# Head norms ahead of a step's blocks, an earlier scan, and difference-attention norms beside their own projections

### Which function is being tuned?

```python
def rms_norm(x, g):
    xf = x.astype(jnp.float32)
    y = xf * lax.rsqrt(jnp.mean(xf * xf, axis=-1, keepdims=True) + RMS_EPS)
    return (y * g.astype(jnp.float32)).astype(x.dtype)

def diff_attention_mixer(h, w_in, q_g, k_g, ...):
    proj = h @ w_in
    q, k, v = jnp.split(proj, 3, axis=-1)
    q = rms_norm(q.reshape(b, s, N_DIFF_HEADS, 2, HEAD_DIM), q_g).transpose(3, 0, 2, 1, 4)
    k = rms_norm(k.reshape(b, s, N_DIFF_HEADS, 2, HEAD_DIM), k_g).transpose(3, 0, 2, 1, 4)
    ...

# neighbourhood attention: rms_norm of its query and key heads, and of the retention's output
# memory: k = rms_norm(rms_norm(mem, g) @ w_kv keys, k_g)
# S5: lax.associative_scan over the 256 tokens of a complex state
```

### What does the change do?

In the head norm's generators ACT now yields behind the root of the unit before, and DVE at the end of a step, so on these two engines a step's norm work stands ahead of the step's blocks. PE's generator (`head_means`) is not touched: there the step's blocks still come first, then the mean of unit t and the spread of unit t - 1. The difference attention's query projection joins the interleaved blocks: two blocks come first, and then unit c of the queries and keys is squared as soon as chunk c is drained. The memory's norms get other counts. The scan's generators start one block earlier, and one block more lies in its steps. The memory's row statistics are taken in two pieces ahead of the scan.

```diff
-        norm_c[0]["after"], norm_c[NH // 2]["after"] = c_q, c_k
+        for c in range(NH // 2):
+            norm_c[c]["chunk"], norm_c[NH // 2 + c]["chunk"] = (c_q, c), (c_k, c)
...
-        S5_FILL = [1] * 28 + [0, 0, 1, 0]
+        S5_FILL = [1] * 29 + [0, 1, 0]
+        C_FILL = [2] * 15 + [1] * 3
+        MEM_FILL = [2, 2, 1, 1, 1, 1]
...
 # PE, ahead of the scan
-            next(items)
             pe.wait_ge(cols_copied, 3)
             s5_turn(0)
             next(items)
...
 # memory's norms, on PE, ACT and DVE
-                      [2, 2, 2, 2])
+                      MEM_FILL)
...
 # difference attention, PE (ACT and DVE alike)
-            dense(c_q, TURN_MIX[1])
-            blocks = join(block_steps(c_k), block_steps(c_v))
-            alternate(head_means(norm_c), blocks, [2] * 8 + [1] * 4)
+            blocks = join(block_steps(c_q, TURN_MIX[1]), block_steps(c_k), block_steps(c_v))
+            for _ in range(2):
+                next(blocks)
+            alternate(head_means(norm_c), blocks, C_FILL)
             pe.wait_ge(normed, norm_c[-1]["n"] + 1)
-            alternate(attend(dif), blocks, [1] * 12)
+            alternate(attend(dif), blocks, [1] * 13)
...
 # ACT, head_roots
+                        if "chunk" in u:
+                            await_chunk(act, *u["chunk"])
...
                         act.activation(score[:, n % 2, :], u["x"].rearrange("p a t -> p (a t)"), ACT.Square)\
                             .then_inc(sq_ready, 1)
-                    yield
                     if 0 <= t - 1 < len(part):
...
                             .then_inc(hroot_ready, 1)
+                    yield
...
 # ACT, ahead of the scan
             s5_trig(0)
-            next(items)
             s5_turned(0)
             next(items)
...
 # DVE, head_norm
                 for t in range(len(part) + 2):
-                    yield
                     if 0 <= t - 1 < len(part):
...
                     if t < 2:
+                        yield
                         continue
...
+                    yield
...
 # DVE, small numbers ahead of the scan
                 dve.tensor_scalar(V(3), V(3), -0.5, None, ALU.max).then_inc(s5_frac0, 1)
+                dve.wait_ge(mem_landed, 16)
+                row_stats(hs, 0)
                 yield
...
-                dve.wait_ge(mem_landed, 16)
-                rms_rows(RMS_MEM, hs)
+                row_stats(hs, 1)
+                chain.settle()
+                mean_of_squares(False)
+                yield
+                row_scale(RMS_MEM)
+                scale_rows(hs)
...
 # DVE, ahead of the scan
             next(items)
-            next(items)
             alternate(s5_steps(), items, S5_FILL)
```

More of the change, by code:

```diff
@@ L1579, in _ @@
             turn_out(TURN_MIX[1], G_MIX + 16)
[L1580 to L1583, removed]
+            blocks = join(block_steps(c_q, dqT), block_steps(c_k, dkT), block_steps(c_v))
+            for _ in range(2):
+                next(blocks)
+            alternate(head_roots(norm_c), blocks, C_FILL)
+            alternate(attend(dif), blocks, [1] * 13)
             act.wait_ge(o_used, dif[-1]["group"] + 1)
@@ L1594, in _, with row_stats, mean_of_squares @@
             chain = Chain(dve, dve_step)
[L1596 to L1605, removed]
+            def row_stats(src, m):
+                for k in range(4):
+                    chain.add(dve.bn_stats(stats[:, m, 6 * k:6 * k + 6], src[:, m, k * COLS:(k + 1) * COLS]))
+            def mean_of_squares(centred):
                 for m in range(MT):
@@ L1616, in mean_squares, with row_scale @@
                     dve.tensor_tensor(mean_sq[:, :], mean_sq[:, :], var, ALU.add).then_inc(ms_ready, 1)
+            def row_scale(call):
                 dve.wait_ge(root_ready, call + 1)
@@ L1619, in mean_squares, with scale_rows @@
                 dve.wait_ge(rstd_ready, call + 1)
-            def rms_rows(call, src):
-                mean_squares(call, src, False)
+            def scale_rows(src):
                 for k in range(2):
@@ L1627, in rms_rows, with mean_squares @@
                         .then_inc(scaled[0], 1)
+            def mean_squares(call, src, centred):
+                if call in STATS_IN_DRAIN:
+                    dve.wait_ge(stats_ready, (D // COLS) * (STATS_IN_DRAIN.index(call) + 1))
+                else:
+                    for m in range(MT):
+                        row_stats(src, m)
+                    chain.settle()
+                mean_of_squares(centred)
+                row_scale(call)
+            def rms_rows(call, src):
+                mean_squares(call, src, False)
+                scale_rows(src)
             def layer_norm(call, l):
@@ L2193, in _ @@
             chain.settle()
[L2194 to L2197, removed]
+            blocks = join(keep_steps(c_q, dqT), keep_steps(c_k, dkT), keep_steps(c_v, dv))
+            for _ in range(2):
+                next(blocks)
+            alternate(head_norm(norm_c), blocks, C_FILL)
+            alternate(attend(dif), blocks, [1] * 13)
             dve.wait_ge(o_used, dif[-1]["group"] + 1)
```

### Where does the old version spend its time?

One profiled execution on the slowest core, in us unless ns is written; L12 is line 12 of the kernel. 1 busy time (PEld: TensorE's weight loads), 2 busy tenths in 40 slices (PEclk: granted clock), 3 DMA queues, 4 the chain that ended last, 5 costly groups with the idle time before them and its releaser, 6 DMA issues.

```text
span 3918.9 us, 48013 instructions
## 1 busy us (share of the span) xinstructions
PE 3661.4 (93%) x20215; PEld 3142.7 (80%) x20215; DVE 2190.3 (56%) x2825; ACT 1653.7 (42%) x2254; POOL 240.1 (6%) x232
## 2 busy tenths in 40 slices
PE   7878799999997999998999999999998899999999
PEld 7766688998986887877888888888777678888887
DVE  5887624565656545556555555554565565555454
ACT  4334323655643433544444434443333344344343
POOL 3552000000010020000000000000000000000000
PEclk9999879999998999999999999999998899999999
DMA  7324446555554664454656656655332356566664
GB/s 208 97 87 142 138 121 184 146 154 140 140 181 126 188 161 125 136 159 114 187 186 191 184 192 186 190 162 161 108 118 93 122 151 191 187 191 184 193 183 150
DMA packets 859383, 613.09 MB, mean 156 GB/s; under 512 B 10370, under 2 KB 752305, under 8 KB 858144
## 3 DMA queue, kind: packets, MB, share of 16 engines
q1 hardware_dynamic: 857072, 602.21, 52.5%
q0 software_dynamic: 2096, 7.81, 0.8%
HBM read 607.82 MB, written 2.16 MB: 156 GB/s over the span
## 4 chain that ended last, share of the span: by engine, by line
PE 85%; DVE 9%; ACT 2%; POOL 2%; issue 1%; SPq 0%; DMA 0%; DVEq 0%; ACTq 0%
PE acc L901 27%; PE acc L894 26%; PE acc L903 13%; PE acc L913 9%; PE psC L1006 2%; DVE wL L1684 2%; PE psA L975 1%; PE psA L1113 1%; PE psB L961 1%; PE psC L961 1%; DVE xtok L1645 1%; DVE arena L1996 1%; ACT wH L1271 1%; PE psA L867 1%; PE psB L989 1%
## 5 line engine op out<-in xcount | busy, mean ns | idle before, releaser
L1684 DVE TENSOR_TENSOR wL<-ring,wH 128x1024 fp32r<-128x1024 f32 x1128 | 1336.6, 1226 | 1149.8 <-ACT wH L1271 1148.8
L1271 ACT CAST wH<-ring 128x1024 fp32r<-128x1024 f32 x1128 | 1126.3, 1047 | 1297.8 <-PE acc L903 646.9
L901 PE MATMUL acc<-act,wH 128*128 128x512 f32 x4480 | 1595.0, 401 | 0.3
L903 PE MATMUL acc<-act,wL 128*128 128x256 f32 x4480 | 1258.2, 281 | 0.0
L901 PEld LDWEIGHTS acc<-act,wH 128*128 128x128 f32 x4480 | 845.1, 189 | 210.1 <-issue 3.8
L903 PEld LDWEIGHTS acc<-act,wL 128*128 128x128 f32 x4480 | 849.7, 190 | 4.8 <-issue 4.3
L894 PE MATMUL acc<-wH,act 128*128 128x512 f32 x1792 | 579.3, 401 | 26.0 <-DVE act L1676 22.8
L913 PE MATMUL acc<-act,wH 128*128 128x256 f32 x2560 | 481.5, 290 | 18.1 <-DVE wL L1684 18.1
L894 PEld LDWEIGHTS acc<-wH,act 128*128 128x128 f32 x1792 | 344.6, 192 | 106.8 <-issue 21.7
L913 PEld LDWEIGHTS acc<-act,wH 128*128 128x128 f32 x2560 | 407.8, 195 | 23.3 <-issue 10.8
L913 PE MATMUL acc<-act,wL 128*128 128x256 f32 x1280 | 365.2, 285 | 0.0
(11 more groups left out here) (296 smaller groups left out, 2624.6 us busy)
## 6 DMA issues: line engine op xcount, KB each, us to landing
ring<-in_w_ffn_in SPq DMA_DIRECT2D x176, 1024.0 KB, 5.8
ring<-in_w_ffn_out SPq DMA_DIRECT2D x88, 1024.0 KB, 5.1
ring<-in_b_w_in SPq DMA_DIRECT2D x64, 1024.0 KB, 6.3
ring<-in_w_in_ab SPq DMA_DIRECT2D x56, 1024.0 KB, 5.5
ring<-in_w_in_c SPq DMA_DIRECT2D x48, 1024.0 KB, 5.8
ring<-in_kv_w SPq DMA_DIRECT2D x24, 1024.0 KB, 5.6
ring<-in_a_w_in SPq DMA_DIRECT2D x16, 1024.0 KB, 7.3
ring<-in_w_xkv SPq DMA_DIRECT2D x16, 1024.0 KB, 6.0
```

The lines of the kernel that those rows point to most:

```text
L901: pe.matmul(bank.rearrange("p (h t) -> p h t", h=2), high[:, t, :], act2[:, t, :, :], start=t == 0, stop=False)
L903: ins = pe.matmul(bank[:, T:2 * T], low[:, t, :], xH[:, t, :], start=False, stop=t == ph.kt - 1)
L1271: act.copy(wH[:, split_slot, cols], ring[:, slot, cols]).then_inc(h_made, 1)
L1684: dve.tensor_tensor(wL[:, split_slot, cols], ring[:, slot, cols], wH[:, split_slot, cols].bitcast(F32), ALU.subtract).then_inc(l_made, 1)
```

### How fast was the old version?

| | before |
|---|---|
| time, median of 3 runs | 3913.45 us (3903.26 to 3919.18) |
| the profiled execution | 3920.65 us, span 3918.9 us |
| PE busy | 3661.4 us (93%) |
| DVE busy | 2190.3 us (56%) |
| ACT busy | 1653.7 us (42%) |
| chain that ended last | PE 85%, DVE 9%, ACT 2%, POOL 2% |

### What happened to the run time?

The edit saved 1.6% of the run time.

The changed kernel takes 3848.87 us (median of four runs) against 3912.28 us before: 63 us less, ratio 0.9838 with a 95% interval of 0.9813 to 0.9864. Three of the four runs lie between 3847.87 and 3849.01 us; the fourth was slow (4619.91 us at a mean granted clock of 0.73 against 0.97) and is left out of the ratio. The profiled execution took 3848.73 us.

The account below looks back on a forecast made before the run. The prediction took the kernel as bound by TensorE (PE busy 93% of the span). Difference attention 24, neighbourhood and memory norms 9 and scan 8 sum to 41 us faster: 3873 us, range 3856 to 3896.

Parts of the forecast that it names:

- Norms ahead of the blocks, in general: Norm units: ACT and DVE work ahead of the step's blocks, so PE's 1.42 us wait for its spread goes.
- Difference attention, 24 us: Difference attention: eight filled units give 17 us, six units without blocks 5 us, one more block in the attention 2 us.
- the eight units beside blocks: Difference attention norms: a filled unit costs 3.9 us beside its two blocks, against 0.79 + 0.97; eight give 17 us.
- the attention gets one block more to hide behind: Difference attention, behind its norms: attention has one more block to hide behind, 2 us gained.
- The six units without blocks, 5 us: Difference attention norms: six units ran without blocks, 16 us for 10.6 us of work; 5 us gained.
- Neighbourhood and memory norms, 9 us: Neighbourhood norms wait 5 us, a table load before a root included, memory norms 4.6 us; 9 us gained of both.
- Scan, 8 us: Scan: starts one block, 5.94 us, earlier, without memory statistics in front; DVE splits one block more inside; 8 us gained.
- The strongest way to the other side: At 28 norm units DVE's low parts come 2 us late, scan gains nothing: about 3936 us; slower by over 0.5%: 0.05.

### Why was the prediction right in direction and too small?

The forecast was 3873 us, 40 us faster; measured was 3848.87, 63 us faster. The main cause is the one that was forecast, and the runs bear it out: on engines that work in order, PE no longer stands waiting, between two blocks of weights, for a small step of ACT or DVE that had been queued behind the end of the same block. What the forecast missed is how much hangs on such a wait. Of the 72 us between the two profiled spans only 38 are idle time of PE (257.5 us before, 220.0 after). The other 34 are busy time with the same matmuls, at a mean granted clock of 0.960 before and 0.969 after: 10 of them in the compression, behind the memory norms, and 17 in the difference attention.

Putting one part back at a time cost 18 us (memory norms), 19 (scan), 14 (difference attention) and 12 (retention and neighbourhood norms), 63 in sum. The kernel before was timed on the same chip as each of these; by the ratios to it the same four are 16, 16, 12 and 8, and in the traces their own stages grew by 17, 21, 13 and 10.5 us. No part carries the result alone. Three steps of the prediction failed: the memory norms were priced at the waits named in the trace, 4.6 us, and the clock behind them at nothing; the scan was said to be paced by DVE and POOL alone, 8 us; and the difference attention was to hide one block more. The retention and neighbourhood waits were counted too low besides.

- **Norms ahead of the blocks, in general.** Right. PE's order was left as it was while ACT and DVE went one step ahead, and in the difference attention PE's waits for the diagonal (the scaling matrix that DVE makes for a norm unit) fell from 11.3 to 0.9 us; a unit costs its own 1.76 us between full chunks.
- **Difference attention, 24 us: too large.** With this part put back alone the kernel took 3862.98 us, 14 more. The norms gave 24 us, of which 5.5 is a block that moved to the attention. The 18.5 us that remain are about what the forecast had for the eight units beside blocks (17 us) and a rest for the bare ones. The step that failed is that the attention gets one block more to hide behind and gives 2 us: its stretch is 163.9 us, and 152.9 with this part put back. The 13th block was not hidden, and it shifted the drains of the value chunks onto the steps in which DVE copies an attention output. With 12 blocks there and the rest kept, the stretch was 154.5 us.
- **The six units without blocks, 5 us: read off one execution.** The forecast took 16 us of the trace less the units' own 10.6 us. From the end of their last block to the attention's first matmul the trace before took 18.3 us at a granted clock of 0.63; two other kernels, one with the code of the kernel before in this whole stage and one with only this part put back, ran the same steps in 12.5 us at 1.00. That the profiled executions before and after differ by 24.5 us in the whole stage, as forecast, is therefore partly luck.
- **Neighbourhood and memory norms, 9 us: mis-sized, 30 by the put-back medians.** The prediction counted the waits that the trace names. For the memory norms it missed what stands behind: put back alone, the kernel took 3867.13 us, 18 more, since the next stage, 128 matmuls of the compression, ran 27.3 us at a granted clock of 0.50 instead of 17.0 at 1.00. The clock falls behind the waits and the bare last unit, and the price is paid by the stage that follows. For the retention and neighbourhood norms it counted 5 us, which the first three waits alone give (5.3); the trace before has 8.3 us in six. With their order put back PE's idle time in the stretch was 8 us and its busy time 2.5 us longer, and the kernel took 12 us more.
- **Scan, 8 us: mis-sized, 19.** The start was right: DVE's first product came 8.6 us earlier. What failed is "the scan is paced by DVE and POOL", by which only the start could count. ACT paced it too: before, the drain of a chunk stood between the copy of the scan's matrices and the next sine, and ACT sat idle 3 us until PE had finished a block. Shifting the blocks by one step, with nothing else changed, cut DVE's idle time for ACT, in front of the first products of the scan's 16 halves, from 25.0 to 3.1 us, took the stretch from the second to the 14th half from 191.1 to 176.4 us and the kernel from 3918.94 to 3907.07.
- **The strongest way to the other side** (the low parts of the weights 2 us late at every norm unit) did not come: PE's wait for low parts in the difference attention is 1.0 us, once.

What stays open: the part of the memory statistics in two pieces was not tried by itself; the run with the scan put back holds it together with the start. And it was not separated whether the waits ahead of the compression or the bare last unit let the clock fall.

### What carries over to other kernels?

When small steps are interleaved with large blocks on engines that work in order, look at where a block's drain falls in the steps of each engine: a shift by one step of the same work was worth 15 us in a stretch of 191 us here (12 us of the kernel's time), and in the attention, where it fell on the wrong step, it cost 9 us together with one block more. Let the helpers run one step ahead of the engine that sets the end, and leave that engine's order as it is. Price a wait with the time of the stage behind it at either granted clock, not by the wait's own length: here waits of 4.6 us and a bare unit cost 17 us. And look at a second execution before taking a clock that one trace shows for a property of the kernel.

### What did the runs show of the hardware?

The granted clock that a stage starts with can stay with it. The compression's 128 matmuls ran at 1.00 throughout in the changed kernel (17.0 us), behind a single wait of 1.4 us, and at 0.50 throughout with the memory norms put back (27.3 us), behind four waits and a last step without a block, though PE was busy all the time in both. All eight profiled kernels fall in with one of the two. In the kernel before, the clock rose from 0.50 to 1.00 only behind them, in the blocks of the next projection.

A second thing was not expected: the 18.3 and 12.5 us of the six bare norm units above come from the same instructions in the same order, at granted clocks of 0.63 and 1.00. Waits alike in length are not alike in price either: in the difference attention of the kernel before, PE ran the 4.3 us behind one wait of 1.42 us at 0.60 (2702.9 to 2707.2 us), and the 12.2 us behind another of 1.42 us at 1.00 (2688.3 to 2700.5 us).
